# Two 64-byte gaps in the on-chip memory of a two-block transformer kernel

**Profile.** One profiled execution on the slowest core, in us unless ns is written; L12 is line 12 of the kernel. 1 busy time (PEld: TensorE's weight loads), 2 busy tenths in 40 slices (PEclk: granted clock), 3 DMA queues, 4 the chain that ended last, 5 costly groups with the idle time before them and its releaser, 6 DMA issues.

```text
span 3059.9 us, 39437 instructions
## 1 busy us (share of the span) xinstructions
PE 2657.5 (87%) x15612; PEld 2312.5 (76%) x15612; DVE 1617.6 (53%) x2580; ACT 1050.3 (34%) x1422; POOL 77.2 (3%) x149
## 2 busy tenths in 40 slices
PE   6678889579889999999656899999999998865999
PEld 5578889479787888879533678887788888844999
DVE  4757888558865565742443345744333334333554
ACT  3335634246534222231233233122331223123553
POOL 0000000000000000000000000000000000000000
PEclk9769999579989999998786789999899998768999
DMA  5324574135552453521000124532222222100454
GB/s 211 109 96 159 193 260 152 69 111 192 191 195 103 146 191 137 179 83 42 1 1 1 56 90 144 200 131 90 76 89 98 98 94 90 35 1 1 145 183 147
DMA packets 98005, 350.80 MB, mean 115 GB/s; under 512 B 10577, under 2 KB 13777, under 8 KB 97617
## 3 DMA queue, kind: packets, MB, share of 16 engines
q1 hardware_dynamic: 77136, 273.43, 25.4%
q0 software_dynamic: 20736, 75.51, 7.2%
HBM read 347.85 MB, written 1.05 MB: 114 GB/s over the span
## 4 chain that ended last, share of the span: by engine, by line
PE 73%; DVE 16%; ACT 7%; issue 3%; DMA 0%; SPq 0%; ACTq 0%; DVEq 0%
PE half L508 19%; PE half L510 19%; PE half L509 19%; PE half L619 3%; DVE PROD L1068 2%; PE half L627 2%; DVE U L1403 2%; ACT PR L904 2%; PE half L589 2%; DVE W_lo L1079 2%; PE half L564 2%; ACT W_hi L865 2%; DVE PR L1171 1%; PE half L842 1%; PE half L554 1%
## 5 line engine op out<-in xcount | busy, mean ns | idle before, releaser
L1079 DVE TENSOR_TENSOR W_lo<-W_raw,W_hi 128x1024 fp32r<-128x1024 f32 x510 | 622.5, 1224 | 868.2 <-ACT W_hi L865 866.6
L508 PE MATMUL half<-H_hi,W_lo 128*128 128x256 f32 (+1 forms) x2848 | 961.4, 338 | 57.6 <-DVE H_lo L1131 19.0
L509 PE MATMUL half<-H_lo,W_hi 128*128 128x256 f32 (+1 forms) x2848 | 951.8, 334 | 0.0
L510 PE MATMUL half<-H_hi,W_hi 128*128 128x256 f32 (+1 forms) x2848 | 951.0, 334 | 0.0
L865 ACT ACTIVATE W_hi<-W_raw 128x1024 fp32r<-128x1024 f32 x510 | 536.8, 1058 | 1162.2 <-PE half L510 1092.2
L508 PEld LDWEIGHTS half<-H_hi,W_lo 128*128 128x128 f32 x2848 | 550.9, 193 | 126.8 <-issue 28.9
L510 PEld LDWEIGHTS half<-H_hi,W_hi 128*128 128x128 f32 x2848 | 551.8, 194 | 50.5
L509 PEld LDWEIGHTS half<-H_lo,W_hi 128*128 128x128 f32 x2848 | 552.7, 194 | 48.6
L508 PE MATMUL half<-HID_hi,W_lo 128*128 128x256 f32 (+1 forms) x1056 | 356.6, 338 | 19.9 <-DVE W_lo L1079 17.5
L509 PE MATMUL half<-HID_lo,W_hi 128*128 128x256 f32 (+1 forms) x1056 | 356.0, 337 | 0.0
L510 PE MATMUL half<-HID_hi,W_hi 128*128 128x256 f32 (+1 forms) x1056 | 356.0, 337 | 0.0
(11 more groups left out here) (166 smaller groups left out, 2215.8 us busy)
## 6 DMA issues: line engine op xcount, KB each, us to landing
W_raw<-wstream SPq DMA_DIRECT2D x510, 512.0 KB, 3.2
A_raw<-adastream POOLq DMA_DIRECT2D x144, 512.0 KB, 3.6
CON<-const SPq DMA_DIRECT2D x1, 1025.5 KB, 8.7
X<-xT SPq DMA_DIRECT2D x1, 1024.0 KB, 5.7
X<-ctxT SPq DMA_DIRECT2D x1, 1024.0 KB, 14.8
SC<-cond SPq DMA_DIRECT2D x1, 1024.0 KB, 11.1
outT<-X SPq DMA_DIRECT2D x1, 1024.0 KB, 4.8
PAR<-par SPq DMA_DIRECT2D x1, 684.0 KB, 11.0
```

Of the source, the lines that this page charges most:

```text
L508: pe.matmul(out, wl, xh, start=start, stop=False, skip_group_check=True)
L509: pe.matmul(out, wh, xl, start=False, stop=False, skip_group_check=True)
L510: return pe.matmul(out, wh, xh, start=False, stop=stop, skip_group_check=True)
L1079: dve.tensor_tensor(W_lo[:, v % RING, :], W_raw[:, v % RING, :], W_hi[:, v % RING, :].bitcast(F32), ALU.subtract).then_inc(S.w_lo, 1)
```

**Old kernel.**

| | before |
|---|---|
| median of three runs | 3061.74 us (3061.31 to 3061.94) |
| profiled execution, its own time | 3061.71 us |
| span of the profiled execution | 3059.9 us |
| mean granted TensorE clock | 0.889 of full |
| TensorE matmul busy (PE) | 2657.5 us, 87% |
| TensorE weight load busy (PEld) | 2312.5 us, 76% |
| VectorE busy (DVE) | 1617.6 us, 53% |
| ScalarE busy (ACT) | 1050.3 us, 34% |
| mean DMA rate | 115 GB/s |

**Computes.**

```python
# first stack, each of 2 layers (D_MODEL 1024, D_FF 2816, SEQ 256)
h = rms_norm(x, norm_mix_g[l])
p = h @ w_in[l]                       # 1024 x 2832
...                                   # conv branch, attention, gated linear attention
x = x + concat([y_a, y_b, y_c]) @ w_out[l]
h = rms_norm(x, norm_ffn_g[l])
u = causal_depthwise_conv(h @ ffn_w_up[l], ...)     # 1024 x 5632
x = x + (silu(u[..., :D_FF]) * u[..., D_FF:]) @ ffn_w_down[l]
...
# second stack, each of 2 layers, on x and on 256 context tokens
x = swiglu_half_step(x, norm_g[l, 0], mod_x, 0, w_ffn_up[l, 0], w_ffn_down[l, 0])
px = modulate(rms_norm_2(x, norm_g[l, 1]), ...) @ w_in[l]
...                                   # two attentions with the context tokens
x = x + mod_x[..., 5, :] * (concat([out_a, out_b]) @ w_out[l])
x = swiglu_half_step(x, norm_g[l, 2], mod_x, 6, w_ffn_up[l, 1], w_ffn_down[l, 1])
```

**Modification.** Two unused arrays of 16 fp32 columns (64 bytes of each partition) are declared, one ahead of `H_hi`, one ahead of `W_raw`. So `H_hi` and `H_lo` lie 64 bytes further on, and the three rings and all that is declared after them 128 bytes further on. No instruction is added, removed or reordered; only start addresses differ. Before, the addresses of X, H, W and HID agree modulo 128; after it, H differs from the others by 64 modulo 128, and the rings, X and HID still agree.

```diff
         X = sb("X", [P, KT, 512])
+        sb("H_pad", [P, 16])
         H_hi = sb("H_hi", [P, KT, 512], F32R)
         H_lo = sb("H_lo", [P, KT, 512], F32R)
+        sb("W_pad", [P, 16])
         W_raw = sb("W_raw", [P, RING, UNIT])
         W_hi = sb("W_hi", [P, RING, UNIT], F32R)
         W_lo = sb("W_lo", [P, RING, UNIT], F32R)
```

**Forecast.** The prediction took TensorE to bound the kernel, with only the pace of matmuls reading H against W open to change. It expected no change, sum 0 us, hence 3061 us, 8 times in 10 between 3028 and 3067 us.

**Outcome.** About level: a run takes 0.30% more time than it did.

The changed kernel takes 3072.33 us (3067.76 to 3083.21, 20 runs) against 3063.96 us (3056.38 to 3075.06, 20 runs) of the kernel before: a ratio of 1.0030, 95% interval 1.0021 to 1.0040. It is slower by some 8 us. The ratios here and with the experiments are estimated from the single runs and are not the quotients of the medians (here 1.0027). The profiled executions have spans of 3070.5 and 3059.9 us.

A forecast was written before the change was run, and what follows sets the result against it.

The forecast's parts named there:

- where the change acts: Matmuls reading H against W, on a path bounded by TensorE: only their pace could move; expected sum 0 us.
- the pair that was taken as the control: Down projection, HID against W: said to agree modulo 128 before and after, record mean 394 against 392 ns.
- no row shows an operand pair whose addresses already differ: Claim about the profile rows before the change, leaving an address collision not excluded, only unsupported.
- a fixed cost of 10.8 ns: Matmuls mixing H and W: some 10.8 ns of each don't depend on its columns; 9408 matmuls, ceiling about 102 us.
- a collision: Moving reads and weight loads clashing when addresses agree modulo 128: gain up to about 102 us, to 2960; faster, chance 0.24.
- the same for either shape, so not a collision: Matmuls of 512 and 256 columns: an equal cost looks more like a fixed cost of changing weights than a collision.
- The slower case: H reads cross a new boundary, adding a tenth of 10.8 ns to each of 9408 matmuls: 3072 us; slower, chance 0.11.

**Why the prediction was wrong.**

The prediction was no change, 3061 us with 3028 to 3067; measured were 3072.33 us against 3063.96, a ratio of 1.0030 (1.0021 to 1.0040). Below, H is the array that the in, out and up projections read (the normalised input, mostly), HID the hidden layer that the down projections read, and W the weights; all three are split arrays in the on-chip memory.

**The main cause.** TensorE's pace depends on the distance between the addresses of a matmul's moving operand and its weights, and the change moved this distance from 0 to 192 modulo 256 bytes for every product of the normalised input with a weight. With 512 columns such a matmul went from 226.9 to 233.4 ns from start to start, with 256 columns from 119.9 to 114.4 ns. The six up projections of 512 columns lost 20.3 us and two more projections 2.4 us; the last up projection gained 6.1 us, and the six projections of the first block 8.6 us. In the two traces, the projections that read the normalised input come to plus 8.5 us; the first block's share differs by up to 4 us between executions of the same pace. The change was undone by moving both operands alike (only the gap ahead of H: 3062.88 us, ratio 0.9998) and made again by moving the weights alone (only the gap ahead of W: 3072.13 us, ratio 1.0034). With the new distance in the stages of 256 columns alone the kernel took 3053.80 us, ratio 0.9968 (0.9954 to 0.9982): without the loss in the wide stages the same idea is a gain.

**Right: where the change acts.** The prediction held that only the pace of the matmuls that combine H with W could move, on a path set by TensorE. So it was; the down projections, whose addresses did not move against each other, stayed within 0.2 us in all.

**Wrong: the pair that was taken as the control.** The prediction took HID and W for a pair that agrees just as H and W did, and found nothing in its records that spoke for a cost of agreement. The step that failed is "the down projection, which agrees modulo 128 before and after, has the same mean in the records as the up projection (394 against 392 ns)". HID did not agree with W: the small arrays ahead of the arena do not fill whole KiB, and HID differed from W by 64 modulo 128 (192 modulo 256) already. So "no row shows an operand pair whose addresses already differ" was false as well; the rows held half of the answer. And the mean of a record does not show the pace: at 394 against 392 ns, the starts were 233.3 against 226.9 ns apart. Nor is agreement the case that costs: with 512 columns it is the fast one. In the kernel before, 100 us of H with 512 columns hold 443 matmuls, 50 us of HID only 216. With unused columns ahead of HID's memory, so that HID agreed with W, 50 us of it held 222.

**Wrong: a fixed cost of 10.8 ns.** The prediction took a part of each matmul that does not depend on its columns, and held that a collision must sit in it. It came from 280.00/1229 with 512 columns and 70.00/587 with 256. The first stretch ran over two up projections and one down projection, so its 227.8 ns is a mix of 226.9 and 233.3. Taken by pairs, a second 256 columns cost 226.9 - 119.9 = 107.0 ns for H and 233.3 - 113.7 = 119.6 ns for HID. The cost that is left is 119.9 - 107.0 = 12.9 ns for H and 113.7 - 119.6 = -5.9 ns for HID, so a fixed cost and a cost of one column describe H's pair before the change, but not HID's. The reading "the same for either shape, so not a collision" hung on this.

**The slower case was named with the right time for another reason, which is luck.** The prediction's 3072 us had every one of the 9408 matmuls that combine H and W slower by a tenth of its fixed cost, because reads would cross some boundary; no run shows one. Measured was a loss of 6.5 ns with 512 columns and a gain of 5.5 ns with 256, not one loss for all.

**A part of the gain was not kept.** In the two up projections of the first block TensorE was busy 6.3 and 5.2 us less, and the stages took 1.4 and 0.5 us less, no more than executions differ (142.4 to 143.2 us in three traces with the old pace of H, 141.8 to 143.3 us in three with the new): VectorE has the same 117 us of work there in 142 to 143 us, and TensorE's waits for the split weights grew from 9.4 to 14.2 and 13.9 us (over the program from 36.3 to 45.9 us; 36.9 and 36.0 us in the two experiments that left H's pace alone, 44.5 us with the new distance in the stages of 256 columns alone). In the stages of 512 columns TensorE has no such wait to hide a loss in, so that loss was paid in full. This is why a nearly even trade is a loss in all: 3 x 1264 matmuls of 512 columns at 6.5 ns are 24.6 us lost, 3 x 1584 of 256 columns at 5.5 ns would be 26.1 us gained had TensorE alone set the time.

**What the clock did.** The mean granted clock was 0.889 before and 0.886 after, and 0.885 in the run with the new distance in the narrow stages alone, which has the shortest of these three spans (3048.5 us). The clock doesn't explain the order. In single runs (the kernel before: those beside the experiments), at each of the seven mean clocks from 0.883 to 0.889 that both kernels showed, every run of the changed kernel was slower than every run of the kernel before (at 0.889: 3067.8 to 3073.8 against 3056.6 to 3061.0 us). The 2.2 us outside the projections and the lower clock (0.92 in place of 1.00) in the last layer's out projection are differences between two executions; they were not taken apart.

**What to carry to other kernels.**

Read TensorE's pace as matmuls counted in a stretch that holds one pair of operands and one width, not as the mean length of a record, and work out the start addresses from all declarations, the small ones too, before a pair is used as a control. A gap that shifts an array for all stages is a trade when stages of different widths read it; here a shift of the columns within a row, in the stages of 256 columns alone, took the gain without the loss (3053.80 us). A faster pace pays only where no other engine's work ends the wait.

**What the runs showed of the hardware.**

That the pace of an fp32r matmul with 128 x 128 weights depends on addresses at all was not expected, nor that the effect has the opposite sign at the two widths. By the difference of the start addresses, moving operand minus weights, modulo 256 bytes, from start to start at the full granted clock (2.4 GHz):

| difference modulo 256 | 512 columns, ns | 256 columns, ns | seen with |
|---|---|---|---|
| 0 | 226.9 | 119.9 | H before; HID with a gap ahead of the arena (226.7, 120.0) |
| 64 | 229.2 | 117.3 | H with gaps of 16 and 48 columns, one run |
| 128 | 232.5 | 119.1 | H with 32 columns ahead of the weights, one run |
| 192 | 233.4 | 114.4 | H after; HID before (233.3, 113.7) |

That the pattern repeats at 256 bytes rests on HID, which paced like difference 0 at a distance of 375 x 256 bytes, an odd multiple of 256, and on the two pairs at 192, whose distances differ by 503 x 256 bytes. Where the roles are swapped, with 128 columns of H as weights and 256 columns of W moving, the pace went from 120.0 to 117.2 ns in the changed kernel: there the difference is +64, and H as the moving operand at +64 paced at 117.3 ns. With the gaps of 16 and 48 columns it is 192 that way round, and the pace was 115.6 ns against H's 114.4 (one run), near but not the same. All of W's operands have the same remainder modulo 256, and the next weights are loaded while a matmul runs (both records start at 2939.83 us in the kernel before), so the runs don't tell whether a matmul's own weights count or the next one's. What in the memory or the array makes the pattern was not shown; a collision of the reads of both operands is only a guess.

The Trainium skill's page "SBUF — State Buffer" (Operand start alignment) lets an fp32 operand start at any multiple of four bytes and calls this a rule on legality, not on speed. The runs add the speed: the operands here were all so aligned, and the pace differed by 6.5 ns.

The Trainium skill's page "TensorE: Matmul & The Clock Gate" (Wait — 56ns, not 53.3ns?) gives a time for the columns and a fixed 2.5 ns for back-to-back matmuls at the fast clock, 215.7 ns with 512 columns. No run here shows that pace: fp32r matmuls that change weights each time took 226.9 to 233.4 ns. An estimate by that page's time for the columns (213.3 and 106.7 ns) leaves 13.6 and 13.2 ns where the addresses agree, but 20.1 and 7.7 ns at a difference of 192: one fixed addend fits both widths only in the first case.
